# Feed-forward in Winograd form: two result buffers that also hold the partial sums, and the first inputs loaded and differenced during the out projection

**Trace summary.** How to read it: one execution, slowest core, us unless ns; L and a number is a source line. 1 busy time by engine, 2 the same in 40 slices (tenths; PEclk the granted TensorE clock), 3 DMA queues, 4 the chain that set the end, 5 groups by cost and what they waited for, 6 DMA issues and landing times. The chain is left out here.

```text
span 3752.9 us, 55153 instructions
## 1 busy us (share of the span) xinstructions
PE 3197.5 (85%) x21933; PEld 3003.2 (80%) x21933; DVE 2186.5 (58%) x3735; ACT 1540.4 (41%) x2594; POOL 540.5 (14%) x538
## 2 busy tenths in 40 slices
PE   4899999996599999995698688888888888888985
PEld 3899999996488888884486688778888888888885
DVE  6233232222488888864565666877645767566774
ACT  6233323221355554531244444433455434455442
POOL 0000000000466665632000000000000000000000
PEclk6999999998799999985799899998999999999997
DMA  5122222324422222302354554567565576565656
GB/s 188 51 62 63 66 73 81 92 64 158 175 79 94 97 85 86 103 29 82 117 178 132 183 202 161 199 182 208 174 228 181 190 218 176 191 212 188 232 168 173
DMA packets 285811, 527.50 MB, mean 141 GB/s; under 512 B 47686, under 2 KB 185084, under 8 KB 281436
## 3 DMA queue, kind: packets, MB, share of 16 engines
q1 hardware_dynamic: 265268, 437.00, 36.0%
q0 software_dynamic: 18432, 69.21, 6.7%
q10 hardware_dynamic: 1856, 17.77, 1.2%
HBM read 346.86 MB, written 177.06 MB: 140 GB/s over the span
## 5 line engine op out<-in xcount | busy, mean ns | idle before, releaser
L2858 PE MATMUL ff_ps<-ff_x_hi,ff_w_hi 128*128 128x352 f32 x2688 | 912.7, 340 | 213.0 <-DVE ff_st L3016 105.6
L2859 PE MATMUL ff_ps<-ff_x_lo,ff_w_hi 128*128 128x352 f32 x2688 | 892.2, 332 | 0.0
L2860 PE MATMUL ff_ps<-ff_x_hi,ff_w_lo 128*128 128x352 f32 x2688 | 891.9, 332 | 0.0
L2858 PEld LDWEIGHTS ff_ps<-ff_x_hi,ff_w_hi 128*128 128x128 f32 x2688 | 530.4, 197 | 245.3 <-DVE ff_st L3016 120.7
L2859 PEld LDWEIGHTS ff_ps<-ff_x_lo,ff_w_hi 128*128 128x128 f32 x2688 | 532.1, 198 | 0.0
L2860 PEld LDWEIGHTS ff_ps<-ff_x_hi,ff_w_lo 128*128 128x128 f32 x2688 | 529.2, 197 | 0.0
L2899 ACT ACTIVATE ff_w_hi<-ff_wp 128x512 fp32r<-128x512 f32 x672 | 398.3, 622 | 280.3 <-PE ff_ps L2860 197.4
L2981 DVE TENSOR_TENSOR ff_w_lo<-ff_wp,ff_w_hi 128x512 fp32r<-128x512 f32 x672 | 456.8, 684 | 73.5 <-ACT ff_w_hi L2899 72.6
L412 PE MATMUL pin_pz<-hi,pin_whi 128*128 128x424 f32 (+1 forms) x1320 | 469.4, 356 | 13.7 <-DVE pin_wlo L528 13.7
L413 PE MATMUL pin_pz<-lo,pin_whi 128*128 128x424 f32 (+1 forms) x1320 | 467.3, 354 | 0.0
L414 PE MATMUL pin_pz<-hi,pin_wlo 128*128 128x424 f32 (+1 forms) x1320 | 467.1, 354 | 0.0
(11 more groups left out here) (537 smaller groups left out, 5195.7 us busy)
## 6 DMA issues: line engine op xcount, KB each, us to landing
ff_wp<-in_w_unit SPq DMA_DIRECT2D x128, 512.0 KB, 5.4
ff_wp<-tmp_w_sums SPq DMA_DIRECT2D x64, 768.0 KB, 9.1
tmp_f<-ff_st POOLq DMA_DIRECT2D x48, 704.0 KB, 8.5
ff_xp<-tmp_f SPq DMA_DIRECT2D x48, 704.0 KB
tmp_yo<-ff_st POOLq DMA_DIRECT2D x48, 704.0 KB, 11.0
tmp_z<-pin_z SPq DMA_DIRECT2D x32, 1024.0 KB, 5.2
tmp_w_sums<-ff_wp SPq DMA_DIRECT2D x32, 768.0 KB, 4.5
mix_rb<-tmp_rows_p SPq DMA_DIRECT2D x16, 1152.0 KB, 6.0
```

The lines of the kernel that those rows point to most:

```text
L2858: pe.matmul(dst, wh, xh, start=(k == 0), stop=False)
L2859: pe.matmul(dst, wh, xl, start=False, stop=False)
L2860: mm = pe.matmul(dst, wl, xh, start=False, stop=(k == KH - 1))
```

**Old kernel.**

| what | value |
|---|---|
| median of 3 runs | 3744.63 us (3740.43 to 3746.38) |
| the profiled execution: time, span | 3754.63 us, 3752.9 us |
| granted TensorE clock, mean | 0.924 |
| busy: TensorE, VectorE, ScalarE, GpSimd | 85%, 58%, 41%, 14% |
| chain that ended last: DMA of the `st` stores | 8% to `tmp_yo` and 8% to `tmp_f` |
| C22 sum L3016: busy, idle before it | 50.0 us, 437.9 us |
| weight split on VectorE L2981, mean of one | 684 ns |
| activation split on VectorE L2985, mean of one | 1617 ns |

**Reference program.**

```python
y, st1 = mixer(h, w_in[l], b_in[l], ..., mix_out_norm[l], w_out[l], st)   # ends in ... @ w_out
x = x + g1 * rmsnorm(y, norm_post_mix[l])
h = rmsnorm(x, norm_pre_ffn[l]) * (1 + sc2) + sh2
f = jnp.square(jax.nn.relu(h @ w_ff1[l])) @ w_ff2[l]
x = x + g2 * rmsnorm(f, norm_post_ffn[l])
```

**Patch.**

`st` gets a second buffer, each with its own store semaphore, and the four separate tiles for partial sums go: P1, P1+P6, P1+P6+P5 and P1+P6+P7 are kept in the quarters of `st` in which the results end. The copy of P1 now waits for the store of two units before, and C22 and C21 wait for the sums whose place or value they take. The tiles of the last norm and its gate take the place of the out projection's raw weights. `xp`, the seven activation blocks, is made ahead of the out projection: the first group's four quarters are loaded from `hT` after its ninth tile step, and their four differences follow the last four tile steps. Finished tiles come one unit later, are loaded ahead of the weights in SyncE's order, and are stored one unit after instead of two. In the first unit, ScalarE splits the raw weight blocks without a wait for the sums, and the sums of unit 1 come behind the splits of unit 0.

```diff
+def load_quarters(sp, xp, src, g, x_in):
+
+    src = src[:, :, tokens(g)]
+    for at, rows, cols in ((X11, slice(0, KH), slice(0, HALF_T)), (X12, slice(0, KH), slice(HALF_T, GRP_T)),
+                           (X22, slice(KH, KT), slice(HALF_T, GRP_T)), (X21, slice(KH, KT), slice(0, HALF_T))):
+        sp.dma_start(xcell(xp, at), src[:, rows, cols]).then_inc(x_in, 16)
...
+                if t == FIRST_TILES + 2:
+                    for u in range(2):
+                        sp.wait_ge(h_out[u], 16 * ((FIRST_TILES + 1 - u) // 2))
+                    sp.wait_ge(w_lo_ready, KT)
+                    load_quarters(sp, keep["xp"], d["hT"], 0, first_in)
...
+            def difference(i):
+                xp = keep["xp"]
+                to, a, b = ((XT1, X12, X11), (XT3, X22, X12), (XT2, X22, XT1), (XT4, X21, XT2))[i]
+                dve.wait_ge(first_in, 64)
+                if i >= 2:
+                    dve.wait_ge(diffs, 2 * i - 3)
+                dve.tensor_tensor(xp[:, to], xp[:, a], xp[:, b], ALU.subtract).then_inc(diffs, 1)
...
+                if t >= T - 4:
+                    difference(t - T + 4)
             modulate(T - 1)
...
-        xp = sb("xp", [P, 7, KH * HALF_T])
+        xp = keep["xp"]
         x_hi, x_lo = (sb(n, [P, PRODUCTS, KH * HALF_T], F32R) for n in ("x_hi", "x_lo"))
         wp = sb("wp", [P, 2, 7, CELL])
         w_hi, w_lo = (sb(n, [P, PRODUCTS, CELL], F32R) for n in ("w_hi", "w_lo"))
-        p1, p16, p167, p165 = (sb(n, [P, HALF_T]) for n in ("p1", "p16", "p167", "p165"))
-        st = sb("st", [P, 2, 2, HALF_T])
-        yt = sb("yt", [P, KT, P])
-        x = sb("x", [P, D])
-        tmp = sb("tmp", [P, D])
-        gate = sb("gate", [P, D])
+        st = sb("st", [P, 2, 2, 2, HALF_T])
+        yt = keep["wr"][:, 0]
+        x, tmp, gate = (keep["wr"][:, i].rearrange("p k c -> p (k c)") for i in range(1, 4))
         stat = sb("stat", [P, 2, 3])
         ps = ctx.enter_context(nc.psum_tensor("ff_ps", [P, PRODUCTS + 1, 512], F32))
-        w_in, s_out = ([S(f"{n}{u}") for u in range(2)] for n in ("w_in", "s_out"))
+        w_in, s_out, st_out = ([S(f"{n}{u}") for u in range(2)] for n in ("w_in", "s_out", "st_out"))
...
+        def stored(eng, units):
+            for u in range(2):
+                eng.wait_ge(st_out[u], 16 * ((units + 1 - u) // 2))
+
+        finished = {(g + 1) * GUNITS + 3 + 3 * i: t for g in range(TGROUPS - 1) for i, t in enumerate(tiles_of[g])}
...
             def load_x(b):
                 g, k = divmod(b, 1 + QB)
-                if b:
-                    sp.wait_ge(xlo_ready, PRODUCTS * b)
+                sp.wait_ge(xlo_ready, PRODUCTS * b)
                 if k:
-                    sp.wait_ge(st_out, 16 * (g * GUNITS + 4 * k))
-                src = (d["f"][k - 1] if k else d["hT"])[:, :, tokens(g)]
-                for at, rows, cols in ((X11, slice(0, KH), slice(0, HALF_T)), (X12, slice(0, KH), slice(HALF_T, GRP_T)),
-                                       (X22, slice(KH, KT), slice(HALF_T, GRP_T)), (X21, slice(KH, KT), slice(0, HALF_T))):
-                    sp.dma_start(xcell(xp, at), src[:, rows, cols]).then_inc(x_in, 16)
+                    stored(sp, g * GUNITS + 4 * k)
+                load_quarters(sp, xp, d["f"][k - 1] if k else d["hT"], g, x_in)
...
-                sp.wait_ge(st_out, 16 * GUNITS * group(n))
+                stored(sp, GUNITS * group(n))
...
             load_w(0)
-            load_x(0)
             load_w(1)
-            sp.dma_start(gate[:], d["gates"][NB:NB + 1, 1, :].broadcast_to([P, D])).then_inc(gate_in, 16)
+            sp.dma_start(gate, d["gates"][NB:NB + 1, 1, :].broadcast_to([P, D])).then_inc(gate_in, 16)
             store_sums(0)
             for n in range(UNITS):
                 if n + 1 < UNITS and is_fresh(n + 1):
                     store_sums(n + 1)
-                if n - 2 in finished:
-                    store_tile(finished[n - 2])
+                if n - 1 in finished:
+                    store_tile(finished[n - 1])
+                if n + 1 in finished:
+                    load_tile(finished[n + 1], n)
                 if n + 2 < UNITS:
                     load_w(n + 2)
                 if loads_block(n):
                     load_x(block_of(n) + 1)
-                if n + 1 in finished:
-                    load_tile(finished[n + 1], n)
...
-                to, src = d["yo"][:, 2 * o:2 * o + 2, tokens(g)], st[:].rearrange("p r h c -> p r (h c)")
+                to, src = d["yo"][:, 2 * o:2 * o + 2, tokens(g)], st[:, n % 2].rearrange("p r h c -> p r (h c)")
                 if k:
-                    pool.dma_start(to, src, accum_op=ALU.add).then_inc(st_out, 16)
+                    pool.dma_start(to, src, accum_op=ALU.add).then_inc(st_out[n % 2], 16)
                 else:
-                    pool.dma_start(to, src).then_inc(st_out, 16)
+                    pool.dma_start(to, src).then_inc(st_out[n % 2], 16)
...
-                if is_fresh(n):
+                if is_fresh(n) and (n or W_OF[i] not in (W11, W12, W22)):
                     act.wait_ge(sums, 4 * (n + 1))
...
             def split_x(b, i):
-                act.wait_ge(diffs, 4 * (b + 1))
+                if b:
+                    act.wait_ge(diffs, 4 * b)
...
                     if i == P1:
-                        if n:
-                            act.wait_ge(c11_ready, n)
-                        act.activation(p1[:], ps[:, P1, 0:HALF_T], ACT.Copy).then_inc(p1_ready, 1)
+                        if n >= 2:
+                            act.wait_ge(st_out[n % 2], 16 * (n // 2))
+                        act.activation(st[:, n % 2, 0, 0], ps[:, P1, 0:HALF_T], ACT.Copy).then_inc(p1_ready, 1)
...
-            diffs_of(0)
             sums_of(0)
-            sums_of(1)
             for i in range(PRODUCTS):
                 split_w(0, i)
                 split_x(0, i)
+            sums_of(1)
             for n in range(UNITS):
+                c11, c12, c21, c22 = (st[:, n % 2, r, h] for r in range(2) for h in range(2))
                 for i in range(PRODUCTS):
                     dve.wait_ge(prod, PRODUCTS * n + i + 1)
                     src = ps[:, i, 0:HALF_T]
                     if i == P6:
                         dve.wait_ge(p1_ready, n + 1)
-                        dve.tensor_tensor(p16[:], p1[:], src, ALU.add).then_inc(p16_ready, 1)
+                        dve.tensor_tensor(c22, c11, src, ALU.add).then_inc(p16_ready, 1)
                     if i == P5:
                         dve.wait_ge(p16_ready, n + 1)
-                        dve.tensor_tensor(p165[:], p16[:], src, ALU.add).then_inc(p165_ready, 1)
+                        dve.tensor_tensor(c12, c22, src, ALU.add).then_inc(p165_ready, 1)
                     if i == P7:
-                        dve.tensor_tensor(p167[:], p16[:], src, ALU.add).then_inc(p167_ready, 1)
-                        dve.wait_ge(st_out, 16 * n)
+                        dve.tensor_tensor(c21, c22, src, ALU.add).then_inc(p167_ready, 1)
+                        dve.wait_ge(p165_ready, n + 1)
                         dve.wait_ge(p167_ready, n + 1)
-                        dve.tensor_tensor(st[:, 1, 1], p167[:], ps[:, P5, 0:HALF_T], ALU.add).then_inc(c22_ready, 1)
+                        dve.tensor_tensor(c22, c21, ps[:, P5, 0:HALF_T], ALU.add).then_inc(c22_ready, 1)
                     if i == P2:
-                        dve.tensor_tensor(st[:, 0, 0], p1[:], src, ALU.add).then_inc(c11_ready, 1)
+                        dve.tensor_tensor(c11, c11, src, ALU.add).then_inc(c11_ready, 1)
                     if i == P3:
-                        dve.tensor_tensor(st[:, 0, 1], p165[:], src, ALU.add).then_inc(c12_ready, 1)
+                        dve.tensor_tensor(c12, c12, src, ALU.add).then_inc(c12_ready, 1)
                     if i == P4:
-                        dve.tensor_tensor(st[:, 1, 0], p167[:], src, ALU.add).then_inc(c21_ready, 1)
+                        dve.wait_ge(c22_ready, n + 1)
+                        dve.tensor_tensor(c21, c21, src, ALU.add).then_inc(c21_ready, 1)
...
+        keep["xp"] = sb("xp", [P, PRODUCTS, KH * HALF_T])
+        out_project(nc, d, keep)
```

More of the change, by code:

```diff
@@ L2418, in rsqrt_refine, with tokens, xcell @@
     steps[0] += 4
+HALF_T = TOK // 6
+GRP_T = 2 * HALF_T
+TGROUPS = TOK // GRP_T
+KH = KT // 2
+CELL = KH * P
+QB = DFF // D
+FF1_UNITS = DFF // (2 * P)
+FF2_UNITS = QB * (D // (2 * P))
+GUNITS = FF1_UNITS + FF2_UNITS
+PRODUCTS = 7
+P1, P6, P5, P7, P2, P3, P4 = range(PRODUCTS)
+SPARE = PRODUCTS
+W11, W12, W21, W22, WS1, WS2, WS4 = range(7)
+WS3 = W21
+X11, X12, X21, X22, XT1, XT2, XT4 = range(7)
+XT3 = X12
+W_OF = (W11, WS2, WS1, WS3, W12, WS4, W22)
+X_OF = (X11, XT2, XT1, XT3, X21, X22, XT4)
+FIRST_TILES = -(-GRP_T // P)
+def tokens(g):
+    return slice(g * GRP_T, (g + 1) * GRP_T)
+def xcell(a, i):
+    return a[:, i].rearrange("p (k c) -> p k c", k=KH)
+def load_quarters(sp, xp, src, g, x_in):
[3 more added lines that the diff above has]
```

(63 more changed lines are left out.)

**Predicted.** The prediction took VectorE's wait for the only result buffer's store, not TensorE, to set each unit's 16.9 us. It took 278 us off the 96 units and 15 us net off the start, forecasting 3450 us, from 3380 to 3550 us.

**Effect.** Run time went down by 5.2%.

| what | before | after |
|---|---|---|
| median on the same chip | 3742.53 us | 3547.62 us (3538.31 to 3550.72) |
| ratio | | 0.9479, 95% interval 0.9452 to 0.9506 |
| the profiled execution: time, span | | 3538.31 us, 3536.5 us |
| granted TensorE clock, mean | | 0.938 |
| busy: TensorE, VectorE, ScalarE | | 88%, 62%, 44% |

The change takes 195 us off; the forecast was 293 us off. The median lies inside the forecast range, 2.4 us from its slow end. That shows in stages that the change leaves alone: the out projection's first product starts at 1844.9 us in the profile before and at 1819.8 us after, and at 1818 to 1826 us in the four experiments. So stages are compared by their own length here.

The account below looks back on a forecast made before the run.

Parts of the forecast that it names:

- the freed wait: Feed-forward: VectorE's C22 sum waits for the only result buffer's store, 5.4 us each; two buffers make it nearly vanish.
- lost clock: Feed-forward: a stretch with 0.50 granted (1.2 GHz) touches 9 matmuls in place of 15; no gain was put on it.
- TensorE's own time for a unit: Feed-forward: the 84 matmuls of a unit need about 12.3 us, so TensorE does not set the 16.9 us.
- 14.0 us for a unit: Feed-forward: each unit falls from 16.9 us to 14.0 us, 2.9 us off, 96 times, 278 us.
- 13.0 us of VectorE: Feed-forward: VectorE, busy 77% in a stretch with activation splits, needs 13.0 us of each 16.9 us unit.
- 10.3 us of DMA: Feed-forward: the DMA needs 0.61 of each 16.9 us unit, 10.3 us.
- stores and weight loads that collide: Feed-forward: with the change, stores and weight loads collide more often; no separate size given.
- case for a slower kernel: Feed-forward: full DMA keeps units at 16.9 us, eleven tiles add some 5 us each, about 3785 us; slower had 0.03.
- The start: Loading and differencing the first activations during the out projection saves 15 us net; TensorE waited 33.0 us for them.
- the partial sums in the result buffer add nothing: Feed-forward: sums kept in the result buffer are the same operations in the same order, costing nothing extra.

**Why the prediction held, and why its gain was too large.**

**The main cause is the freed wait, as forecast.** Before, VectorE held its sums back until the only result buffer was stored: 436 us of waits, behind which the weight splits of the next unit stood too. With that one wait put back into the changed kernel, all else left as changed, it took 3746.6 us against 3547.6 us, which is the time of before (ratio 1.0022), and its units took 198 us more. Of the other parts, the early start of the first activations leaves the units' time within 4 us, and the new order of the finished tiles lengthens it. The prediction also named lost clock, without a price: over the units the mean granted clock rose from 0.94 to 0.96, and TensorE was busy 64 us less for the same instructions, besides standing 107 us less. That the time fell inside the range is partly luck: it did so by 2.4 us, and the runs of this kernel lie 12 us apart.

**The step that failed is TensorE's own time for a unit.** The prediction took 12.3 us from a 2 us stretch that touched 15 matmuls, counting 14 of them as whole. (Fourteen in 2 us would even give 12.0 us for 84; where 12.3 us comes from it does not say.) But a matmul of 352 columns is shown for 323 ns while the next starts 159 ns after it, so two are in flight, and 2 us touch (2000 + 323) / 159 = 14.6 of them. At 159 ns the 84 matmuls take 13.3 us, and no unit in any trace of these kernels was faster. The number stood in the trace of before: its fastest units took 13.3 us too. The Trainium skill warns on the page "Perfetto Trace Analysis", section "Identifying the Most-Contended Engine", that matmul busy time is no good measure of the distance to the peak, because matmuls are pipelined. This trace bears the warning out, with 323 ns shown and 159 ns paid, though that section has pipelined instructions look smaller in a trace and here each looks longer. By the Trainium skill's page "TensorE: Matmul & The Clock Gate", section "Back-to-back issue gap", a lone matmul of 352 columns would be an estimated 352 / 2.4 + 2.5 = 149 ns, and a stream of large ones would come out below that formula. Here the stream took 159 ns, above it, and the measurement decides.

**How much of the miss that step is depends on how the forecast is read.** The prediction took 14.0 us for a unit, behind 12.3 us of TensorE, 13.0 us of VectorE and 10.3 us of DMA, and did not say how these add up; 15.1 us were measured, 1.1 us more, 105 us over the 96 units. Read as 12.3 us and 1.7 us for waits, the 1.0 us that TensorE was put too low is nearly all of it, and the 1.7 us were sized right: 1.8 us were measured, some 170 us in all (1449.0 us to the end of the last unit less 96 times 13.3 us). Read from VectorE's 13.0 us, the waits were put too low instead, and that 13.0 us itself, taken from one stretch, was too high: VectorE is busy 11.3 us for a unit on average (1084.7 us over 96).

**What stands above TensorE's time had another reason than the one forecast.** The prediction named stores and weight loads that collide. The DMA's share over the units rose only from 0.60 to 0.66. It was full where a block's activations were loaded (1.06 over 13.5 us), but two such full units took 13.4 and 13.3 us once VectorE did not stand for that load ahead of its other work. Two causes were found by moving one piece of work each. VectorE works in order and stood up to 11 us for the next block's activations with the sums of the running unit behind it: with the differences moved to the end of their unit the kernel took 3505.5 us, 42 us less. And SyncE stood 25 us at each finished tile with the next weights behind it: with the old order of these tiles, in which it stood 10 us, the kernel took 3511.1 us, 36 us less. Of the 170 us, 57 us lie in the first group's units of the second weight (16.9 us each), where neither helped (17.2 and 16.7 us). Their cause was not isolated; VectorE is busy 83% there. Of VectorE's order the Trainium skill says the same ("Perfetto Trace Analysis", section "Tensor Engine Instruction (MATMUL, LD_WEIGHTS)": its queue is strictly first in, first out). This trace agrees: VectorE stood idle 11.15 us while sums behind that wait were due.

**The prediction's case for a slower kernel was real in one part, but small.** It had each unit stay at 16.9 us if the DMA filled up, which didn't happen, and some 5 us more at each of eleven finished tiles through SyncE's wait. That second part did happen: with the old order of the tiles the units took 28 us less than with the change, 2.6 us for a tile. It should have stood in the sum as a cost and not only in the scenario. It is also the likely reason why the units took 26 us longer than before the change when only the wait for the store was put back: 25 of the 26 us lie in the stages where most of these tiles come. The wait put back together with the old order was not run, so that stays an argument.

**The start was right.** 15 us were forecast for loading the first activations early, and from the out projection's first product to the feed-forward's first it was 18 us less. With the first load and its differences put back into the feed-forward, that stretch was 15 us longer than with the change (242.4 us against 227.2 us), and the kernel took 3559.0 us. The four subtractions in the out projection cost nothing there.

**That the partial sums in the result buffer add nothing** also held: VectorE is busy 1084.7 us over the units and was busy 1068.0 us; with the wait put back, and these sums still in place, it was busy 1070.1 us.

**What to carry to other kernels.**

When a wait goes away, the stage can come down to what its busiest engine needs by itself, and no further: take that from the spacing of its instructions in a long stretch without gaps, not from the count in a short one, and look for the fastest unit that the old trace already holds. Then ask of every queue that works in order what stands behind each of its waits: here the change left one such place, a load that VectorE awaits six products too early, and made another worse, a store that SyncE awaits ahead of the weights. Mending either one alone gave some 40 us.

**What the runs showed of the hardware.**

- A matmul of 128x128 by 352 columns started every 159 ns at a granted clock of 1.00 (336 in 53.3 us), while the profile shows each for 323 ns.
- In the long unit TensorE stood from 2870 us to 2877 us. Its granted clock was 0.50 (1.2 GHz) when it started again, and 1.00 (2.4 GHz) from 2884 us; in between 2 us touched 9 matmuls in place of 14. With the differences later the clock was 1.00 in the same unit and the two around it.

```profile
2870.00:2872.00 2.00, 0.02 (x1) 0.00 (x0) 1.97 (x2) 0.46 (x1) 0.00 (x0) 1.00 0.77 313
...
2876.00:2878.00 2.00, 0.89 (x3) 0.92 (x4) 2.00 (x5) 1.34 (x1) 0.00 (x0) 0.50 0.00 0
2878.00:2880.00 2.00, 2.00 (x9) 2.00 (x8) 1.90 (x4) 0.00 (x0) 0.00 (x0) 0.50 0.00 0
...
2884.00:2886.00 2.00, 2.00 (x14) 2.00 (x14) 2.00 (x4) 1.97 (x3) 0.00 (x0) 1.00 0.79 247
```

- With a block's activations (four loads of 704 KB) and the weights in flight the DMA moved 339 GB/s at a full share (1.06) over 13.5 us. The 48 activation loads from `tmp_f` took 13.2 us at the median from issue to landing, and the 48 stores of the same size in the units of the first weight 7.6 us.
